# Feed-forward layer with seven block products in place of eight, and block sums on VectorE

## The edit

Two neighbouring hidden blocks now form a pair (11 pairs, of which the first is still done the old way) and the tokens two halves of 128. A pair's product is a 2 x 2 block product, with the inner dimension (1024) and the pair's outer one both halved for the weights, and done with seven block products and sums of blocks on both sides. `up_pair` has seven calls of `product`, each of 2 branches x 4 inner blocks, all with 128 token columns. The second half, `down_pair`, does the same for two output blocks, with 11 inner blocks a product. All of `up` comes first, then all of `down`: the hidden activations and their sums for all pairs are kept in SBUF. VectorE makes the sums of weight blocks (`up_weights`, `down_weights`), of activations (`sx`, `hidden_sums`) and of products (`u2`, `u3`, `cs`, and into `x` for the down half). Weights come in one contiguous load a pair, through three buffers. The loads of `wz` and `wqkv` for the second layer are issued at other points.

```diff
+            def product(q, r, first, weights, moving):
+                sides, kn = weights.shape[1], weights.shape[2]
+                for a in range(sides):
+                    for k in range(kn):
+                        ins = mm(ps[:, region(q, r), a * P:(a + 1) * P], weights[:, a, k, :], moving[:, k, :],
+                                 first and a == 0 and k == 0, k == kn - 1, skip_group_check=True)
+                ins.then_inc(prod, 1)
+
+            def up_pair(p):
+                raw, t = f13[p % 3], tw[p % 2]
+                b11, b21, b12, b22 = [raw[:, :, k:k + 4, c] for c in (TA, TB) for k in (0, 4)]
+                pe.wait_ge(in_f13[p % 3], 16 * (p // 3 + 1))
+                ...
+                product(p, 0, True, b11, xn[:, 0:4, TA])
+                pe.wait_ge(sx_done, SX0 + 2)
+                pe.wait_ge(tw_done, 4 * (p - 1) + 3)
+                product(p, 1, True, t[:, 1], sx[:, 1])
+                ...
+                product(p, 2, True, b12, sx[:, 0])
+                pe.wait_ge(u2_out, U2 + p)
+                pe.wait_ge(sx_done, SX0 + 3)
+                product(p, 1, False, t[:, 0], sx[:, 2])
+                pe.wait_ge(tw_done, 4 * p)
+                ...
+                product(p, 3, True, t[:, 2], xn[:, 4:8, TB])
+                pe.wait_ge(u1_out, U1 + p)
+                product(p, 0, False, b21, xn[:, 4:8, TA])
+                pe.wait_ge(u3_out, U3 + p)
+                pe.wait_ge(sx_done, SX0 + 4)
+                product(p, 2, False, b22, sx[:, 3])
...
             up_unscaled(0)
             summed_mean(1, 7, sq0)
             up_unscaled(1)
-            for f in range(NF):
-                if f + 2 < NF:
-                    up(f + 2)
-                down(f)
+            for p in range(1, NPAIR):
+                up_pair(p)
+            for d in range(ND):
+                down_pair(d)
...
+            def up_weights(p, i):
+                raw, t = f13[p % 3], tw[p % 2]
+                ...
+                if i == 0:
+                    dve.wait_ge(in_f13[p % 3], 16 * (p // 3 + 1))
+                    step(V.tensor_tensor(t[:, 0], b22, b12, ALU.subtract), tw_done)
+                    step(V.tensor_tensor(b12, b12, b11, ALU.subtract), tw_done)
+                else:
+                    step(V.tensor_tensor(t[:, 1], b22, b12, ALU.subtract), tw_done)
+                    step(V.tensor_tensor(t[:, 2], b21, t[:, 1], ALU.subtract), tw_done)
...
+            def hidden_sums(p):
+                h = [hs[:, p, i, :] for i in range(8)]
+                dve.wait_ge(hid_done, p + 1)
+                step(V.tensor_tensor(h[4], h[3], h[2], ALU.add))
+                V.tensor_tensor(h[6], h[0], h[3], ALU.subtract)
+                step(V.tensor_tensor(h[5], h[4], h[0], ALU.subtract))
+                V.tensor_tensor(h[7], h[1], h[5], ALU.subtract).then_inc(hs_done, 1)
...
+            for p in range(1, NPAIR):
+                ...
+                dve.wait_ge(prod, prods(p, P6))
+                V.tensor_tensor(u2, u1, r[1], ALU.add).then_inc(u2_out, 1)
+                if p + 1 < NPAIR:
+                    up_weights(p + 1, 0)
+                dve.wait_ge(prod, prods(p, P7))
+                step(V.tensor_tensor(u3, u1, r[1], ALU.add))
+                V.tensor_tensor(both[1], pair_of(u3), pair_of(r[2]), ALU.add).then_inc(u3_out, 1)
+                if p + 1 < NPAIR:
+                    up_weights(p + 1, 1)
+                if 3 <= p < 7:
+                    down_weights(0, p - 3)
+                dve.wait_ge(prod, prods(p, P4))
+                V.tensor_tensor(both[2], pair_of(u3), pair_of(r[3]), ALU.add)
+                dve.wait_ge(prod, prods(p, P3))
+                dve.wait_ge(u2_out, U2 + p)
+                V.tensor_tensor(both[0], pair_of(u2), pair_of(r[2]), ALU.add).then_inc(c_done, 1)
+                dve.wait_ge(silu_done, p + 2)
+                dve.wait_ge(c_done, C0 + p)
+                V.tensor_tensor(hs[:, p, 0, :], silp[:, 0, :], r[0][:, TB], ALU.mult)
+                V.tensor_tensor(hs[:, p, 1:4, :], silp[:, 1:4, :], cs[:, 1, :, :], ALU.mult).then_inc(hid_done, 1)
+                hidden_sums(p)
```

More of the change, by code:

```diff
@@ L23 @@
 RS = NF // 2
-GROUPS = [(0, 4), (4, 8), (8, 11)]
+NPAIR = NF // 2
+ND = KD // 2
+NPROD = 7
+P1, P6, P5, P7, P4, P2, P3 = range(1, NPROD + 1)
 E = 8
@@ L220, in hybrid_rglru_rwkv7_mlstm_moe @@
         DSC = misc[:, 66:82].rearrange("p (j c) -> p j c", j=4)
[L223 to L228, removed]
+        tw = [view(W, RA + 3072 * i, "p (c w k n) -> p c w k n", c=3, w=2, k=4, n=P) for i in range(2)]
+        f13 = [view(W, RA + 6144 + 4096 * i, "p (w k n) -> p w k n", w=2, k=KD, n=2 * P) for i in range(3)]
+        f2 = [view(W, at, "p (h i n) -> p h i n", h=2, i=NPAIR, n=2 * P) for at in (RC, RA + 14336, RA + 4224, RA + 14336)]
+        td = [view(W, at, "p (c i n) -> p c i n", c=3, i=NPAIR, n=P) for at in (RC + 5632, RA, RA + 9856, RA)]
+        TMP = RA + 20480
+        u1, u2, u3 = [W[:, TMP + T * i:TMP + T * (i + 1)] for i in range(3)]
+        cs = view(W, TMP + 3 * T, "p (w c t) -> p w c t", w=2, c=3, t=P)
+        silp = view(W, TMP + 6 * T, "p (c t) -> p c t", c=4, t=P)
+        sil0 = view(W, TMP + 3 * T, "p (b t) -> p b t", b=2, t=T)
+        hid0 = view(W, TMP + 6 * T, "p (b t) -> p b t", b=2, t=T)
+        hs = view(S, 0, "p (i c t) -> p i c t", i=NPAIR, c=8, t=P)
+        sx = view(S, 12640, "p (c k t) -> p c k t", c=4, k=4, t=P)
         xw0 = view(S, 2048, "p (k t) -> p k t", k=KD, t=T)
@@ L244, in hybrid_rglru_rwkv7_mlstm_moe @@
         zs = view(S, take(2048), "p (j t) -> p j t", j=8, t=T)
-        sq1 = view(S, at, "p (k t) -> p k t", k=KD, t=T)
+        sq1 = view(W, RC + KD * D + KD * 40, "p (k t) -> p k t", k=KD, t=T)
         sq2 = view(S, 2 * KD * SLOTS, "p (k t) -> p k t", k=KD, t=T)
@@ L248, in hybrid_rglru_rwkv7_mlstm_moe @@
         xc1 = view(S, take(2048), "p (j t) -> p j t", j=8, t=T)
-        xw1 = view(S, at, "p (k t) -> p k t", k=KD, t=T)
+        xw1 = view(S, 12640, "p (k t) -> p k t", k=KD, t=T)
         dlog = view(S, take(768), "p (b t) -> p b t", b=2, t=T + P)
@@ L321, in hybrid_rglru_rwkv7_mlstm_moe @@
         in_u = [sem(f"in_u{i}") for i in range(9)] + [in_late]
-        in_w1, in_w3, in_w2 = in_u[0:3], in_u[3:6], in_u[6:9]
-        U_BASE, D_BASE = [2] * 9 + [3], 1
+        in_f13, in_f2 = in_u[0:3], in_u[3:7]
+        U_BASE, D_BASE = [4, 4, 3, 1, 1, 1, 1, 0, 0, 3], 1
         in_xm, in_z, in_qkv, in_wo1, in_rt, in_wrt = sem("in_xm"), sem("in_z"), sem("in_qkv"), sem("in_wo1"), sem("in_rt"), sem("in_wrt")
@@ L354, in hybrid_rglru_rwkv7_mlstm_moe @@
         lexp, LE0 = kk_root, 1
-        up_done, silu_done, hid_done, down_done = [sem(n) for n in ("up_done", "silu_done", "hid_done", "down_done")]
-        xw_done, raw_out, down_fin = sem("xw_done"), sem("raw_out"), sem("down_fin")
+        up_done, silu_done, hid_done, prod = [sem(n) for n in ("up_done", "silu_done", "hid_done", "prod")]
+        xw_done, raw_out, tw_done = sem("xw_done"), sem("raw_out"), sem("tw_done")
+        u1_out, U1 = lgate_out, 4
+        u2_out, U2 = scaled, 2
+        u3_out, U3 = low_done, LV - 2
+        c_done, C0 = lgelu, 1
+        sx_done, SX0 = ln_c, 1
+        hs_done, HS0 = lth, 1
+        td_done, TD0 = st_out, NC - 1
         gt_done, p1, rows_in, row_m, rows_done, gtr_done, gtok_out = [sem(n) for n in
@@ L458, in half, with prods, region @@
             return slice(HD * i, HD * i + HD)
+        def prods(q, i):
+            return NPROD * (q - 1) + i
+        def region(q, r):
+            return r if q % 2 == 0 else (6, 7, 4, 5)[r]
+        TA, TB = slice(0, P), slice(P, 2 * P)
         @block.sync
@@ L474, in _ @@
             sp.dma_start(wo0, A["l0_w_out"].rearrange("(k p) n -> p k n", p=P)).then_inc(in_wo0, 16)
[L476 to L483, removed]
@@ L485, in _, with load13, load2 @@
-            f1 = A["l0_ffn_w1"].rearrange("(k p) n -> p k n", p=P)
-            f3 = A["l0_ffn_w3"].rearrange("(k p) n -> p k n", p=P)
-            f2 = A["l0_ffn_w2"].rearrange("(s p) n -> p s n", p=P)
+            def load13(p):
+                sp.dma_start(f13[p % 3], A["ffn13"][p * P:(p + 1) * P, :].rearrange("p (w k n) -> p w k n", w=2, k=KD)).then_inc(in_f13[p % 3], 16)
+            def load2(d):
+                sp.dma_start(f2[d], A["ffn2"][d * P:(d + 1) * P, :].rearrange("p (h i n) -> p h i n", h=2, i=NPAIR)).then_inc(in_f2[d], 16)
@@ L488, in _ @@
             sp.wait_ge(y_lru, 1)
             sp.wait_ge(y_done, 4)
-            for g, (s0, s1) in enumerate(GROUPS):
-                sp.dma_start(w1r[:, :, s0 * P:s1 * P], f1[:, :, s0 * P:s1 * P]).then_inc(in_w1[g], 16)
-                sp.dma_start(w3r[:, :, s0 * P:s1 * P], f3[:, :, s0 * P:s1 * P]).then_inc(in_w3[g], 16)
+            for p in range(3):
+                load13(p)
             sp.wait_ge(wo_done, 4)
-            for g, (s0, s1) in enumerate(GROUPS):
-                sp.dma_start(w2r[:, s0:s1, :], f2[:, s0:s1, :]).then_inc(in_w2[g], 16)
@@ L496, in _ @@
```

(189 more changed lines are left out.)

## The computation

```python
def even_layer(x, ...):
    ...
    y = jnp.concatenate([y_lru, y_rw], axis=-1).astype(x.dtype)
    x = x + y @ w_out
    return x + swiglu(rms_norm(x, norm_ffn), ffn_w1, ffn_w3, ffn_w2)
```

## Baseline

| | |
|---|---|
| time, median of 3 | 1188.88 us |
| span of the profiled execution | 1185.6 us |
| TensorE busy | 1136.4 us (96%) |
| VectorE busy | 279.9 us (24%) |
| ScalarE busy | 157.3 us (13%) |
| 350 to 400 us: TensorE / VectorE / ScalarE busy | 50.00 / 1.68 / 1.53 us |
| 350 to 400 us: granted TensorE clock, DMA share | 1.00, 0.11 |
| DMA rate, each of the last 18 full slices of 29.6 us | 422 to 426 GB/s |

### One profiled run, no edit

The page is one execution under the profiler, slowest core; times in us unless marked ns, Lnnn a source line. Parts: engine busy times, 40 slices in busy tenths (PEclk is TensorE's granted clock), DMA queues, the critical chain, the costliest instruction groups (busy, mean ns, idle before and its releaser), DMA issues.

```text
span 1185.6 us, 24639 instructions
## 1 busy us (share of the span) xinstructions
PE 1136.4 (96%) x11243; PEld 786.5 (66%) x11243; DVE 279.9 (24%) x680; ACT 157.3 (13%) x340; POOL 52.6 (4%) x56
## 2 busy tenths in 40 slices
PE   7999999999999999999999999999998999999965
PEld 6889878888888888874477667776653334444321
DVE  5756544000000266442310100110101011001003
ACT  4416212000000125422000000000000000000001
POOL 0012000000000000000101001001010010000000
PEclk9999799999999999999999999999999999999999
DMA  9700095475100617687999999999999999999995
GB/s 340 299 1 2 3 362 223 142 269 191 55 1 1 273 75 286 283 343 284 391 425 423 421 425 424 425 423 423 423 424 425 426 422 426 422 425 422 425 422 204
DMA packets 65311, 358.02 MB, mean 302 GB/s; under 512 B 5396, under 2 KB 15140, under 8 KB 37296
## 3 DMA queue, kind: packets, MB, share of 16 engines
q1 hardware_dynamic: 61616, 347.26, 72.1%
q0 software_dynamic: 3136, 8.95, 2.0%
q10 hardware_dynamic: 448, 0.17, 0.1%
HBM read 350.80 MB, written 6.70 MB: 302 GB/s over the span
## 4 chain that ended last, share of the span: by engine, by line
PE 72%; SPq 17%; DMA 8%; DVE 1%; issue 1%; ACT 0%; DVEq 0%
PE ps L701 72%; SPq L531 10%; SPq L536 6%; DMA x<-in_moe 5%; DMA W<-in_moe 3%; DMA W<-in_l_w_in 0%; PE ps L763 0%; DVE W L1814 0%; DVE xn L2227 0%; PE ps L1090 0%; ACT S L1638 0%; DVE W L1840 0%; DVE S L1818 0%; ACT S L1409 0%; PE ps L1128 0%
## 5 line engine op out<-in xcount | busy, mean ns | idle before, releaser
L701 PE MATMUL ps<-W,S 128*32 128x352 f32 (+4 forms) x6216 | 506.3, 468 | 22.6 <-DMA W<-in_moe 20.3
L701 PEld LDWEIGHTS ps<-W,S 128*32 128x32 f32 (+2 forms) x6216 | 275.4, 112 | 238.8 <-issue 148.8
L701 PE MATMUL ps<-xn,W 128*128 128x256 f32 (+1 forms) x1392 | 307.3, 380 | 0.0
L701 PEld LDWEIGHTS ps<-xn,W 128*128 128x128 f32 (+1 forms) x1392 | 262.8, 189 | 39.8 <-issue 3.3
L701 PE MATMUL ps<-S,W 128*128 128x256 f32 (+2 forms) x648 | 140.4, 375 | 7.1 <-DMA W<-in_l_w_in 7.1
L2167 DVE TENSOR_TENSOR S<-S,ps 128x352 f32<-128x352 f32 x42 | 21.9, 521 | 519.0 <-ACT S L1576 516.3
L701 PEld LDWEIGHTS ps<-S,W 128*128 128x128 f32 (+2 forms) x648 | 117.1, 191 | 23.6 <-issue 8.2
L701 PE MATMUL ps<-S 128*32 128x352 f32 (+4 forms) x1488 | 126.4, 466 | 3.9 <-DMA S<-in_moe 3.8
L701 PEld LDWEIGHTS ps<-S 128*32 128x32 f32 (+1 forms) x1488 | 63.2, 113 | 56.7 <-issue 37.2
L1576 ACT ACTIVATE S<-ps 128x352 f32<-128x352 f32 x42 | 17.7, 462 | 545.2 <-PE ps L701 542.9
L1903 DVE TENSOR_TENSOR S<-S,ps 128x256 f32<-128x256 f32 x20 | 8.4, 421 | 194.6 <-ACT S L1486 194.6
(11 more groups left out here) (300 smaller groups left out, 423.0 us busy)
## 6 DMA issues: line engine op xcount, KB each, us to landing
W<-in_moe SPq DMA_DIRECT2D x116, 1408.0 KB, 32.1
W<-in_moe SPq DMA_DIRECT2D x44, 1024.0 KB, 32.1
S<-in_moe SPq DMA_DIRECT2D x33, 1024.0 KB, 32.1
W<-in_l_ffn_w SPq DMA_DIRECT2D x12, 2048.0 KB, 13.3
S<-in_moe SPq DMA_DIRECT2D x12, 1408.0 KB
x<-in_moe SPq DMA_DIRECT2D x11, 1024.0 KB
W<-in_l_ffn_w SPq DMA_DIRECT2D x6, 1536.0 KB
W<-in_l_w_in SPq DMA_DIRECT2D x4, 2048.0 KB, 19.1
```

Of the source, the lines that this page charges most:

```text
L701: return nc.tensor.matmul(o, l, r, start=start, stop=stop, **kw)
```

## Timing with the edit

The edit saved 1.5% of the run time.

The changed kernel takes 1170.38 us (median of 4 runs, 1168.29 to 1171.09), the kernel before 1188.29 us in the same comparison (median of 4, 1187.43 to 1189.4): 17.9 us less, a ratio of 0.9851 with a 95% interval of 0.9837 to 0.9865.

What follows compares the result with a forecast made beforehand. The prediction took TensorE to bound the feed-forward part: 214 us of matmuls become 191, 23 us less, minus 2.5 us of gaps gives 20.5, rounded to 21. It forecast 1168 us, range 1163 to 1177.

Steps and rivals of the forecast that it cites:

- 992 wide records become 1736 narrow ones of 0.110 us, 23 us less: Feed-forward matmuls past the first pair: 214 us of 256-column records become 191 us of 128-column records, 23 us less.
- the weight load stays hidden: TensorE, feed-forward: with fresh 128 x 128 weights, halving the columns nearly halves a record's time, to 0.110 us.
- The strongest way to slower: Long runs of narrow matmuls lay bare each 0.19 us weight load, 330 us; kernel about 1305 us; chance of slower 0.05.
- VectorE's sums stay hidden, with gaps of 2.5 us: Feed-forward steady state: VectorE 9.3 to 11 us per up pair against TensorE's 12.3, about 10 against 17 per down pair.
- The gap forecast in the first pair: TensorE waits 1 to 2 us in the first pair, as `u2` stands behind token sums and the first hidden sums.
- The seam between up and down: TensorE waits 1 to 2 us there, as the last pair's hidden sums must end before the second product.
- The gain passes whole to the end: After the feed-forward part: all is chained to TensorE's end, expert loads move earlier equally; 20.5 us gain, rounded to 21.
- The second layer's later weight load: The later load of `wz` was said to have some 30 us before its use.

## Looking back

### Why the time fell, and where the prediction was right and wrong

The change does the feed-forward layer's 2 x 2 block products with seven products in place of eight, on half as many token columns, and gives VectorE the sums. The main cause of the 17.9 us is the missing product, and not the new loads or the new order: with an eighth product put back beside the other seven, everything else kept, the kernel took 1199.02 us, 11.5 us more than the kernel before instead of 17.9 less.

The part of the traces that the change alters, all feed-forward work behind the first pair and 6.9 us of wide matmuls after it, took 221.01 us before and 202.11 after. The account of the difference, from records (a float32 matmul is two in the trace) and their spacing: halving the columns makes 1984 narrow records of 992 wide ones, and as a narrow one takes 0.1117 us and a wide one 0.2158, that alone costs 221.6 - 214.1 = 7.5 us. The kernel with eight plain products and no sums shows this cost: the part took 228.46 us, 7.45 more than before, and the kernel 1195.9 us beside 1187.48. Leaving out the eighth product takes 248 records off, 248 x 0.1117 = 27.7 us. Gaps give 1.3 back. 7.5 - 27.7 + 1.3 = -18.9 us, which is what the two traces have.

The prediction was 1168 us, 1163 to 1177, from four steps:

- *992 wide records become 1736 narrow ones of 0.110 us, 23 us less.* The count was right, and so was the direction. This step was mis-sized: 0.110 came from four narrow records that followed wide ones, and in long runs they come every 0.1117 us, 193.9 us in place of 191, so 20.2 us less and not 23. The prediction said that 0.110 might be high and rounded its gain up for that; it was low.
- *"the weight load stays hidden".* Here the prediction failed in kind. It is not the columns that set the 0.1117 us: with an eighth product of only 64 columns the part took 229.30 us, exactly as with 128. The kernel before had shown it already: ten records of 8 columns with 128 x 128 weights took 1.28 us. Records with 64 x 64 weights come every 0.029 us, so what is left is the load of the 128 x 128 weights. At 128 columns column time (0.108 us by half of a wide record, an estimate) and load time are so near to each other that the error came to only 3 us, which was luck; at 64 columns it would have been nearly a factor of two. The Trainium skill, in "TensorE: Matmul & The Clock Gate", LDWEIGHTS (loading the stationary operand), gives a load's time as its weight columns divided by 1.2, in nanoseconds, which makes an estimate of 107 ns for 128 columns. The measured spacing of 111.7 ns lies 5 ns above that, so for 128 x 128 weights the page and the runs agree on what bounds. For weights with few rows they don't: five records with 8 x 128 weights took 0.40 us, 80 ns each. The strongest way to slower, each load laid bare at the 0.19 us that the trace prints for one, did not come: loads overlap each other and the matmuls, and the printed length is not the spacing.
- *VectorE's sums stay hidden, with gaps of 2.5 us.* Right in kind: VectorE was busy 37.70 of 50 us, 9.4 us a pair of 12.5 (some 9.3 was forecast, though the terms listed for it add up to 9.0), and TensorE kept its spacing. The gap forecast in the first pair did not come. The seam between up and down came (0.58 us of idle time), and one that was not foreseen: the fourth down pair's weights landed late, VectorE waited 5.04 us, and TensorE 0.24. Together the part holds 1.3 us beyond its records, 1.2 less than forecast, and that made up for part of the first step's error.
- *The gain passes whole to the end.* Nearly: 18.9 us in the feed-forward part, 17.9 in the medians, within an interval of 16.0 to 19.4 (0.9837 and 0.9865 of the time before). The profiled executions differ by 16.6 us, as the rest of the program took 770.6 us in place of 768.1; 1.6 of these 2.5 us is a longer dip of the granted clock at the first expert (8.91 beside 7.27 us for the same records). Of three further kernels with the new loads and order one had the long dip and two the short one, so it may belong to the single execution; whether the change makes the long one likelier stays open. The second layer's later weight load, issued at 391.71 us, caused no wait of TensorE.

### What to carry to other kernels

A scheme with fewer products is paid on TensorE by narrower matmuls: first work out what the narrow shape costs with the plain number of products (7.5 us here), and set it against the products saved (27.7). The spacing of narrow records is to be taken from many in a row, start to start. To see whether columns bind, look for records with the same weights and still fewer columns: if they come no faster, as here with 64 and with 8 columns, narrowing saves nothing more, and only fewer weight loads do. The share of the weight load is a hint and no proof, as it reads whole at any spacing below the 0.19 us that one load is printed as. A second engine's sums are free so long as they fit in the bound engine's time for each pair; what they cost then lies at the seams, where sums or loads for the next stage are not ready.

### What the runs showed of the hardware

- A float32 record with 128 x 128 weights of its own comes every 0.1117 us with 128 columns and with 64, and every 0.2158 us with 256; ten with 8 columns took 1.28 us, no less than ten with 128 would. With 64 x 64 weights 862 records took 25.33 us, 0.029 each. So the narrow ones are bound by their weights and not by their columns.
- A busy VectorE (75% of a stretch, operands in SBUF, which TensorE reads too) left TensorE's spacing as it was: 450 records in 50 us with it and without it.
- At the same place in the program, with the same 112.9 us of work ahead of it, the granted clock dipped for a longer time in some executions: the same records took 7.24, 7.26 and 7.27 us in three traces and 8.91 and 8.92 in two.
